# Paged latent attention: each cache page fetched in two parts instead of one

## The edit

Each fetch of a sample becomes two: the columns 0 to 383 (latents turned and rotary keys) start behind the scores of sample n - 2, and the columns 384 to 639 (values) behind its value product. The scores wait for the first part alone, the value product for the second. Each queue issues them in the order first part, second part, sample after sample, and reads the page numbers for each part.

```diff
-def fetch_pages(eng, a, pages, ct, n, landed, part):
+def fetch_pages(eng, a, pages, ct, n, landed, part, cols=slice(0, 2 * KVL + PAGE)):
...
         for j in range(UNR):
-            eng.dma_start(ct[:, bass.ds(UNR * p + (HALF * part + j), 1)].rearrange("k o f -> k (o f)"),
-                          a["cache"][bass.ds(page[j], 1)].rearrange("o k f -> (o k) f")).then_inc(landed, 16)
+            eng.dma_start(ct[:, bass.ds(UNR * p + (HALF * part + j), 1), cols].rearrange("k o f -> k (o f)"),
+                          a["cache"][bass.ds(page[j], 1), :, cols].rearrange("o k f -> (o k) f")).then_inc(landed, 16)
...
+        keys_landed = [s.sem(f"keys_landed{b}") for b in range(4)]
+        values_landed = [s.sem(f"values_landed{b}") for b in range(4)]
...
                 for n in range(2, TS):
+                    pool.wait_ge(scored, n - 1)
+                    fetch_pages(pool, a, pages, ct[n % 2], n, keys_landed[2 + n % 2], 1, slice(0, WT))
                     pool.wait_ge(weighed, n - 1)
-                    fetch_pages(pool, a, pages, ct[n % 2], n, landed[2 + n % 2], 1)
+                    fetch_pages(pool, a, pages, ct[n % 2], n, values_landed[2 + n % 2], 1, slice(WT, WT + KVL))
...
                 for n in range(2, TS):
+                    sp.wait_ge(scored, n - 1)
+                    fetch_pages(sp, a, pages, ct[n % 2], n, keys_landed[n % 2], 0, slice(0, WT))
                     sp.wait_ge(weighed, n - 1)
-                    fetch_pages(sp, a, pages, ct[n % 2], n, landed[n % 2], 0)
+                    fetch_pages(sp, a, pages, ct[n % 2], n, values_landed[n % 2], 0, slice(WT, WT + KVL))
...
                 def sample_scores(n):
-                    pe.wait_ge(landed[n % 2], 8 * NPG * (n // 2 + 1))
-                    pe.wait_ge(landed[2 + n % 2], 8 * NPG * (n // 2 + 1))
+                    for part in range(2):
+                        if n < 2:
+                            pe.wait_ge(landed[2 * part + n], 8 * NPG)
+                        else:
+                            pe.wait_ge(keys_landed[2 * part + n % 2], 8 * NPG * (n // 2))
...
                     if n >= 2:
                         pe.wait_ge(rows_read, n - 1)
+                        for part in range(2):
+                            pe.wait_ge(values_landed[2 * part + n % 2], 8 * NPG * (n // 2))
```

## The computation

```python
def latent_scores(q_abs, q_pe, c_kv, k_pe):
    s = jnp.einsum('bqhc,bkc->bhqk', q_abs, c_kv) + jnp.einsum('bqhr,bkr->bhqk', q_pe, k_pe)
    return s.astype(jnp.float32) * MLA_SCALE

def mla_sample_attention(q_abs, q_pe, c_new, kpe_new, c_past, kpe_past):
    s_past = latent_scores(q_abs, q_pe, c_past, kpe_past)
    s_new = latent_scores(q_abs, q_pe, c_new, kpe_new)
    ...
    p = jax.nn.softmax(jnp.concatenate([s_past, s_new], axis=-1), axis=-1)
    o = jnp.einsum('bhqk,bkc->bqhc', p[..., :P].astype(c_past.dtype), c_past)
    ...

c_past = cache_mla_latent[e][page_table].reshape(bs, past_len, KV_LORA)
k_past = cache_mla_krope[e][page_table].reshape(bs, past_len, ROPE_DIM)
```

## The kernel as it stood

| what | before |
|---|---|
| median of 3 runs | 3960.69 us |
| profiled execution, its span | 3964.0 us |
| PE busy over the span | 3786.9 us (96%) |
| POOL busy over the span | 1516.3 us (38%) |
| DMA, mean over the span | 175 GB/s |
| PE busy, 308 to 440 us | 103.54 us of 132.00 |
| page fetches within attention | 96 of 320.0 KB |

### Its profile

One profiled execution on the slowest core, in us unless ns is written; L12 is line 12 of the kernel. 1 busy time (PEld: TensorE's weight loads), 2 busy tenths in 40 slices (PEclk: granted clock), 3 DMA queues, 4 the chain that ended last, 5 costly groups with the idle time before them and its releaser, 6 DMA issues. The chain is left out here.

```text
span 3964.0 us, 70335 instructions
## 1 busy us (share of the span) xinstructions
PE 3786.9 (96%) x25721; PEld 3548.6 (90%) x25721; DVE 2487.0 (63%) x4757; ACT 1097.2 (28%) x1445; POOL 1516.3 (38%) x1121
## 2 busy tenths in 40 slices
PE   8878889999999999999999988999999999999998
PEld 8864679999999998999998578999999999899997
DVE  3643357787752247888886946788763226787886
ACT  2211233233332221222213444223333222222222
POOL 0002000078888435444420000028888815444441
PEclk9889889999999999999999999999999999999999
DMA  7245423355676569999965222335576557998994
GB/s 263 73 169 222 145 85 102 112 136 130 172 174 144 162 183 259 267 262 257 268 189 191 85 74 88 107 120 136 134 181 163 139 173 215 259 263 261 257 266 130
DMA packets 346179, 695.38 MB, mean 175 GB/s; under 512 B 116993, under 2 KB 176514, under 8 KB 345666
## 3 DMA queue, kind: packets, MB, share of 16 engines
q1 hardware_dynamic: 221890, 563.33, 45.0%
q0 software_dynamic: 124160, 130.48, 16.5%
HBM read 559.66 MB, written 133.40 MB: 175 GB/s over the span
## 5 line engine op out<-in xcount | busy, mean ns | idle before, releaser
L1786 POOL DMA_INDIRECT summed_gates<-experts_over_s_gate_s,experts_over_s_at_gate x512 | 906.0, 1770 | 1004.1 <-DVE experts_over_s_at_gate L2210 833.6
L1848 PE MATMUL ps<-peer_xh,experts_ul 128*128 128x260 f32 x4096 | 1163.2, 284 | 0.0
L1850 PE MATMUL ps<-peer_xh,experts_uh 128*128 128x260 f32 x4096 | 1160.2, 283 | 0.0
L1849 PE MATMUL ps<-experts_over_x_xl,experts_uh 128*128 128x260 f32 x4096 | 1158.4, 283 | 0.0
L2050 DVE TENSOR_TENSOR experts_ul<-experts_u,experts_uh 128x1024 fp32r<-128x1024 f32 x512 | 626.9, 1225 | 719.4 <-ACT experts_uh L1949 716.3
L1949 ACT ACTIVATE experts_uh<-experts_u 128x1024 fp32r<-128x1024 f32 x512 | 540.2, 1056 | 974.9 <-PE ps L1916 526.2
L1848 PEld LDWEIGHTS ps<-peer_xh,experts_ul 128*128 128x128 f32 x4096 | 774.8, 189 | 0.0
L1850 PEld LDWEIGHTS ps<-peer_xh,experts_uh 128*128 128x128 f32 x4096 | 771.1, 188 | 0.0
L1849 PEld LDWEIGHTS ps<-experts_over_x_xl,experts_uh 128*128 128x128 f32 x4096 | 771.0, 188 | 0.0
L1914 PE MATMUL ps<-experts_over_a_ah,experts_ul 128*128 128x448 f32 x2048 | 752.2, 367 | 10.9 <-DVE experts_over_a_al L2278 10.6
L1916 PE MATMUL ps<-experts_over_a_ah,experts_uh 128*128 128x448 f32 x2048 | 750.5, 366 | 0.0
(11 more groups left out here) (391 smaller groups left out, 4747.5 us busy)
## 6 DMA issues: line engine op xcount, KB each, us to landing
experts_u<-peer_u SPq DMA_DIRECT2D x256, 512.0 KB, 3.7
experts_u<-peer_v SPq DMA_DIRECT2D x256, 512.0 KB, 5.9
hidden<-experts_act SPq DMA_DIRECT2D x256, 260.0 KB, 2.1
experts_act<-hidden SPq DMA_DIRECT2D x256, 224.0 KB, 7.0
experts_over_b_g<-summed_gates SPq DMA_DIRECT2D x64, 512.0 KB, 6.3
gates<-experts_over_b_g SPq DMA_DIRECT2D x48, 512.0 KB, 3.3
experts_over_b_g<-gates SPq DMA_DIRECT2D x64, 384.0 KB, 8.1
mla_ct<-cache POOLq DMA_DIRECT2D x64, 320.0 KB, 6.9
```

The costliest lines, as they stand in the source:

```text
L1786: pool.indirect_dma_start(out=summed_gates.rearrange("(n o) -> n o", o=1), out_offset=bass.IndirectOffsetOnAxis(ap=at_gate[:, t, n:n + 1], ...
L1848: pe.matmul(o, ul[:, b % 4, c], xh[:, c, h, 0:TH], start=(c == 0), stop=False)
L1849: pe.matmul(o, uh[:, b % 4, c], xl[:, c, h, 0:TH], start=False, stop=False)
L1850: mm = pe.matmul(o, uh[:, b % 4, c], xh[:, c, h, 0:TH], start=False, stop=(c == KC - 1))
```

## Measured

The edit hardly moved the run time (+0.41%).

The changed kernel took 3982.84 us, median of 5 runs (3977.87 to 3986.81), beside 3967.99 us of the kernel before over 5 runs (3957.14 to 3971.2). The ratio is 1.0041 with a 95% interval of 1.0025 to 1.0056: a small loss, surely not a gain.

The account below looks back on a forecast made before the run. GpSimd's queue was taken as the bottleneck: first group at 314.6 us, the last 23 x 5.4 us later at 438.8, then landing and value product to 447 to 448 instead of 435.5, about 12 us lost: 3973 us, range 3963 to 3984.

Parts of the forecast that it names:

- the period of a group of four pages on GpSimd's queue: GpSimd's queue in the attention stage: one group of four pages starts every 5.4 us, whatever the bytes per page.
- The forecast end of the stage: Last value product of the attention stage: ends near 447 to 448 us, where before it ended at 435.5.
- the start of the first group: First page group on GpSimd's queue: starts at 314.6 us, 3.4 us after the scores of sample 0 end near 311.2.
- The tail behind the last group's start: Stage end: last group begins at 438.8 us, issued by 441.3, some 3 us to land, value product of 2 us.
- three waits of TensorE for pages: TensorE before the scores: idle 23.9 us in three waits, which should all vanish as far as bandwidth goes.
- two fetches a sample: GpSimd's queue: 21.6 us a sample instead of 10.8, against a step of 12.4 us, so it never catches up.
- The forecast loss: Whole kernel: all else follows the stage, so it loses about 12 us, to 3973 us, 0.3%.
- The rival, groups at 3.8 us: GpSimd's queue: smaller parts read or issue faster, most of 23.9 us returns, about 3940 us; over 0.5% faster given 0.07.

## Review

### Why the prediction was right in its mechanism and short in a size

The main cause of the outcome: the two queues that fetch the cache pages were made the bottleneck of the attention stage, GpSimd's above all. Every fetch of four pages pays 2.9 us for reading the page numbers and the loop beside 2.5 us for its four DMAs, and the change makes twice as many. GpSimd's queue needs 22.5 us for a sample on which TensorE works 12.4 us at full clock. From the first scores to the last value product the stage took 144.1 us instead of 127.2: TensorE waits 30.6 us instead of 23.9, and works more slowly because its granted clock falls in and behind the waits. Shown by experiment: with the page numbers read only once, in an unrolled loop, the kernel took 3941.67 us, 41 us less than the changed kernel's 3982.84; with them read twice over it took 4033.77 us, 51 us more.

- The step that failed is the period of a group of four pages on GpSimd's queue. It was taken as 5.4 us, with the sentence that neither the issue nor the page reads depend on how many bytes a page has. Within a first part it held (411.34 to 416.74 us); the other groups of that sample came after 5.79, 5.89 and 5.60 us, and the mean of all 23 intervals is 5.6. Over the 23 intervals the term is 128.9 us against 124.2 forecast, 4.7 us short. The DMAs of a second part start 0.72 us apart, not 0.65, and the queue ran 144 register operations for its 96 DMAs, where 48 ran for 48 before: one more for each DMA of a second part. Why it is needed stays open. The column offset alone does not explain it, since the kernel that issued both parts in one loop ran 96 for its 96.
- The forecast end of the stage, 447 to 448 us, came out as 457.58 in the profiled execution, the slowest of five. Of these 10 us, 4.7 are the period. Another 7.0 are the start of the first group, put at 314.6 us and measured at 321.65: the stage opened 0.65 us later, and TensorE then worked at half the clock until the first scores ended. With both parts put behind the value product, a kernel that is the same up to there, that stretch ran at full clock, so this is not the change's. The tail behind the last group's start was about 1.7 us shorter than allowed for.
- The tail also ran another way. It was forecast as the last values landing and a value product of 2 us behind them. The last value product began without a wait; the last wait is the one of 8.50 us at the scores before it, for a first part, and from those scores to the end are 11.7 us.
- What the change was good for was seen rightly, but not how much. It was said that three waits of TensorE for pages, 23.9 us, are what an earlier start could give back, and that as far as bandwidth goes all three should vanish. With the page numbers read once, the waits fell to 7.1 us and the kernel was 0.72% faster than before; four short waits stayed, with the DMA engines full at 355 to 363 GB/s.
- That the change would not give them back was seen rightly. The argument was that a group of four pages takes 5.4 us whatever its size, so that two fetches a sample are 21.6 us against 12.4. In the profile after, the queue runs from 321.65 to 453.26 us without a gap longer than 3.3 us. With the split kept but the pages read once, in one loop behind the value product, the kernel took 3967.89 us, as long as before: the DMAs doubled and shortened were not the loss.
- The early start counts once. With both parts put behind the value product, the kernel took 3991.08 us, 8.2 us more than the changed one, and the stage 9.7 us more, of which 8.9 are the later first fetch. A queue that never catches up keeps the head start of its first fetch and gains nothing at any later one.
- The forecast loss, 12 us or 0.31%, lies inside the measured 0.41% (0.25 to 0.56%). Most of the distance from 3973 to 3982.84 us is the base: the sum stood on three runs with a median of 3960.69 us, and with five the kernel before has 3967.99. That the loss in time came out so near is partly luck: in the two profiled executions the stage ended 22 us later and the span was 21 us longer, while the medians differ by 15. How much of this is the clock at the opening, in the executions that have no profile, isn't shown.
- The rival, groups at 3.8 us, did not come: nothing in reading or issuing got faster with smaller parts. Even at 14.2 us a sample, for eight reads and sixteen DMAs, the queue had to save half of its reads to get near the 12.4 us of TensorE.

In "DMA: Bandwidth & Descriptors", section "Latency and other measured facts", the Trainium skill gives a floor of about 600 ns for a `tensor_load`, and says that the compiler unrolls it four times to amortize it. The load instruction alone is 0.288 us here, below that; a whole read, with its register operations, is 0.6 us in a group of four and 0.56 us with eight in a row. No run here reads fewer than four in a row, so what the unrolling saves isn't shown.

What stays open: the kernel that read the page numbers once gained 28 us by its median, but its stage is only 20.4 us shorter. What follows the last value product is 9 us shorter in its profile (3519 against 3528 us), and 7.5 us shorter in that of the kernel that read them twice over, with nothing changed there; the interval, 18 to 39 us, holds both.

### What to carry to other kernels

A fetch has a price on its queue before it has one on the DMA engines: count what the sequencer does for each (reading an index, register arithmetic, the issue), multiply by the fetches per step, and compare with the step. Splitting a transfer to start a part earlier doubled that price here (10.8 to 22.5 us a sample); with the indices kept in registers it still rose to 14.2 to 16.0 us. A queue whose period is longer than the step turns an earlier start into a single gain at the beginning and a new wait at every step after. To see which it is, look at the timeline of the issuing engine: even gaps with no releaser, for as long as the stage lasts, are a queue at its limit, however small its busy share looks.

### What the runs showed of the hardware that was not expected

With the pages in two parts the top rate of the DMA engines was lower. Stretches of the kernel that read the page numbers once (PE, PEld, DVE, ACT, POOL busy; granted clock; DMA share, GB/s):

```profile
345.00:365.00 20.00, 18.06 (x168) 11.41 (x171) 7.64 (x22) 4.23 (x12) 9.60 (x19) 1.00 1.06 360
365.00:385.00 20.00, 17.70 (x129) 8.65 (x122) 5.74 (x16) 2.71 (x8) 13.49 (x26) 0.91 1.04 355
385.00:405.00 20.00, 19.33 (x144) 11.94 (x146) 6.34 (x19) 4.81 (x14) 11.55 (x22) 1.00 1.05 363
```

With a share of 1.04 to 1.06 the engines are full at 355 to 363 GB/s; with whole pages, in the kernel before, they were full at 395 (share 1.03, 365 to 385 us). So in this kernel the two limits meet: 5.24 MB per sample at 360 GB/s are 14.6 us, the queue needs 14.2. By the Trainium skill, "DMA: Bandwidth & Descriptors", section "Why small descriptors are slow (HBM only)", each packet carries a fixed overhead of about 3 cycles beside one per 32 bytes; as an estimate from that page, rows of 1,024 and 1,536 bytes would lose 9% and 6%, and rows of 2,560 bytes 4%, so 2 to 5% against whole pages. The measured 8 to 10% has the same direction and is larger. No run here changes the row length alone; a part of a page is also no longer one contiguous piece of memory.

TensorE's clock at the opening of the stage differed between the profiled executions with no cause in the change. Stretch 306 to 316 us, same columns, of the changed kernel and then of the one that starts both parts behind the value product, whose instructions are the same up to there:

```profile
306.00:316.00 10.00, 10.00 (x38) 6.04 (x41) 3.05 (x11) 1.13 (x4) 0.00 (x0) 0.50 0.00 0
```

```profile
306.00:316.00 10.00, 9.06 (x57) 4.43 (x55) 5.37 (x16) 1.91 (x6) 0.00 (x0) 1.00 0.00 0
```

The granted clock is 0.50 (1.2 GHz) in one and 1.00 (2.4 GHz) in the other, after the same work: TensorE was busy for 7.92 of the 10 us before in both, where the granted clock was 0.88 in the mean and 1.00. It was 0.50 in the changed kernel and in the kernel that issued both parts in one loop, and cost the changed kernel's profiled execution about 6.4 us up to the end of the first scores; in the kernel that read the page numbers once it was 0.90, in the other three 1.00. What decides it stays open.
